# One decoder layer on eight cores: the V projection is issued between the steps of the Q/K projection and norm instead of behind them

## The chip, the cores and the metric

The kernel runs on the 8 cores of one Trainium2 chip. Each core computes two of the sixteen sequences, with no traffic between cores. The metric is the device time of the slowest core in microseconds (us), lower is better.

## The reference

One layer of a hybrid decoder in float32, for x of shape (16, 2048, 1024). Only the second step is touched by the change.

```python
x = x + 0.5 * swiglu(rms_norm(x, ffn1_norm), ffn1_w1, ffn1_w3, ffn1_w2)
h = rms_norm(x, mix_norm)
aq, ak, av, hq, hf, hi, hg = split(h @ w_in, [512, 512, 512, 512, 512, 512, 512])
aq = partial_rope(rms_norm(aq per head of 64, q_norm))      # 8 heads, 16 of 64 columns rotated
ak = partial_rope(rms_norm(ak per head of 64, k_norm))
A = dilated_attention(aq, ak, av)      # patterns (128,1), (512,4), (2048,16)
R = hgrn2(hq, hf, hi, hg)              # 4 heads, chunks of 64
x = x + concat(A, R) @ w_out
x = x + 0.5 * swiglu(rms_norm(x, ffn2_norm), ffn2_w1, ffn2_w3, ffn2_w2)
```

## The kernel before

A core goes through its two sequences one after the other. For each it runs the first FFN in two halves of 1024 tokens (`ffn`), the attention in two halves of four heads (`attention_half`), the recurrence (`hgrn`), the output projection (`wout`) and the second FFN. The residual of 2048 tokens and the normed, transposed activations `hTm` stay on chip; weights come in by DMA from the POOL queue.

Nothing is scheduled at run time. `Prog.op` records each instruction with the keys it reads and writes; each engine then executes its instructions in the order in which they were recorded, and `emit` puts a semaphore wait in front of each that needs another engine's result. `Prog` also keeps a rough clock of its own (`dur`, `eng_free`, `last_end`), which the recurrence already uses to choose between Python generators; the attention does not use it in the kernel before.

`attention_half` begins with three weight loads (L452 to L454: Q, K and V columns of `w_in` for four heads). Then comes the part that is called the projection stage here; it occurs four times, once for each half of each sequence. It has two sections, one behind the other:

- Q/K section, 16 token tiles `tt` of 128. `qk_mm(tt)` (L462) is eight accumulating matmuls of 512 columns into one PSUM bank (ps0 to ps5 in turn). `qk_X(tt)` forms the norm's factors: a square on ACT (L472) into `qn`, a sum on DVE (L474), a square root on ACT (L476), a reciprocal on DVE (L478). `qk_Y(tt)` applies them on DVE: multiply by the factors (L488), by the gains (L490), four products and two sums for the rotation (L497 to L503), while ACT copies the unrotated columns (L505). Then PE transposes the tile (L508, four matmuls into ps6 or ps7) and ACT copies it to `qkT` (L510). The order in the program is mm(tt+2), X(tt+1), Y(tt). `qn`, `qr` and `rt` have two slots each, taken from the memory of the third V array, which is not written yet.
- V section, 3 x 16 tiles. For each of three token orders (plain, every 4th, every 16th) and each of 16 tiles, eight matmuls of 256 columns (L541) go into one of six banks, and ACT (L548) and DVE (L550) take turns to cast the tile into `Vaug`. Ahead of it DVE fills the ones in `Vaug` (L524).

The attention proper (`stage_S`, L604, and what follows) needs `qkT` and `Vaug`.

The functions that the diff touches:

Of the kernel before, what the change touches and what calls it, by code (L numbers as in the profile page):

```python
# [8 lines left out]
F32 = mybir.dt.float32  # L9
BF16 = mybir.dt.bfloat16  # L10
# [175 lines left out]
class Rot:  # L186
# [4 lines left out]
    def next(self):  # L191
        it = self.items[self.i % len(self.items)]
        self.i += 1
        return it

def build(stage=3, dbg=False, nseq=2):
# [21 lines left out]
    with ExitStack() as st:  # L219
# [10 lines left out]
        rt = sb("rt", [128, 1, 4, 64], F32)  # L230
# [5 lines left out]
        def carve(off, shape, dt):  # L236
            n = int(np.prod(shape[1:]))
            nb = n * (4 if dt == F32 else 2)
            assert off % 4 == 0 and off + nb <= ARENA_BYTES, (off, shape)
            a = arena[:, off // 2:(off + nb) // 2]  # L240
            if dt == F32:
                a = a.bitcast(F32)
            if len(shape) == 3:
                a = a.rearrange("p (a b) -> p a b", b=shape[2])
            elif len(shape) == 4:
                a = a.rearrange("p (a b c) -> p a b c", b=shape[2], c=shape[3])
            elif len(shape) == 5:
                a = a.rearrange("p (a b c d) -> p a b c d", b=shape[2], c=shape[3], d=shape[4])
            return a

        hTm = hTb.rearrange("p (k t) -> p k t", t=2048)
# [9 lines left out]
        A0 = 32768  # L261
        xn_m = [carve(A0 + i * 2048, [128, 1024], BF16) for i in range(2)]
        o = A0
        wqk = carve(o, [128, 8, 512], BF16); o += 8192
# [2 lines left out]
        Vaug = []  # L267
        for b in range(3):
            Vaug.append(carve(o, [128, 16, 2, 192], BF16)); o += 12288
        rden = carve(o, [128, 512], F32); o += 2048  # L270
        o += 2048
        pt = [carve(A0 + i * 1024, [128, 512], BF16) for i in range(6)]
        VA2 = A0 + 8192 + 4096 + 16384 + 2 * 12288
        qn2 = [carve(VA2 + i * 2048, [128, 512], F32) for i in range(2)]
        qr2 = [carve(VA2 + 4096 + i * 1024, [128, 512], BF16) for i in range(2)]
        rt2 = [carve(VA2 + 6144 + i * 1024, [128, 4, 64], F32) for i in range(2)]
        qn_a = carve(o, [128, 512], F32); o += 2048
        sq_a = qn_a
        qr_a = carve(o, [128, 512], BF16); o += 1024
        assert o <= ARENA_BYTES, o  # L280
        o = A0
        wi = carve(o, [128, 8, 512], BF16); o += 8192
# [24 lines left out]
        for i in range(4):  # L307
# [12 lines left out]
        p = Prog(nc)  # L320
        PSK = lambda b, h=None: [("ps", b)]
# [5 lines left out]
             reads=["cf"], writes=["lbt0"])  # L327
        p.op("dve", lambda e: e.tensor_tensor(out=lbt[:, 4:8], in0=cf[:, LBL + 4:LBL + 8], in1=cf[:, LBL:LBL + 4], op=ALU.subtract),
             reads=["cf"], writes=["lbt1"])
# [110 lines left out]
        rot_full = Rot([0, 1, 2, 3, 4, 5])  # L440
        rot_half = Rot([(b, 0) for b in range(6)])
# [4 lines left out]
        def hslot(bh):  # L446
            b, h = bh
            return psf[b][:, h * 256:(h + 1) * 256]

        def attention_half(hf):  # L450
# [5 lines left out]
            qbank = {}  # L456

            def qk_mm(tt):
                bk = rot_full.next()
                qbank[tt] = bk  # L460
                for kc in range(8):
                    p.op("pe", lambda e, kc=kc: e.matmul(psf[bk][:, :], lhsT=hTm[:, kc, tt * 128:(tt + 1) * 128], rhs=wqk[:, kc, :],  # L462
                                                       start=(kc == 0), stop=(kc == 7)),
                         reads=[("hTm", tt), ("wqk", 0), ("wqk", 1)], writes=PSK(bk))

            def qk_X(tt):
                bk = qbank[tt]
                sl = tt % 2
                qn_s = qn2[sl]
                qn3 = qn_s.rearrange("p (h d) -> p h d", d=64)  # L470
                kqn = ("qn", sl)
                p.op("act", lambda e: e.activation(out=qn_s[:, :], in_=psf[bk][:, :], func=AF.Square, scale=0.125),  # L472
                     reads=PSK(bk), writes=[kqn])
                p.op("dve", lambda e: e.tensor_reduce(out=ss8[:, sl, :], in_=qn3, axis=AX.X, op=ALU.add),  # L474
                     reads=[kqn], writes=[("ss8", sl)])
                p.op("act", lambda e: e.activation(out=rs8[:, sl, :], in_=ss8[:, sl, :], func=AF.Sqrt, bias=EPS, scale=1.0),  # L476
                     reads=[("ss8", sl)], writes=[("rs8", sl)])
                p.op("dve", lambda e: e.reciprocal(out=rs8[:, sl, :], in_=rs8[:, sl, :]), reads=[("rs8", sl)], writes=[("rs8", sl)])  # L478

            def qk_Y(tt):  # L480
# [26 lines left out]
                for j in range(4):  # L507
# [2 lines left out]
                p.op("act", lambda e: e.copy(out=qkT[:, :, tt * 128:(tt + 1) * 128], in_=psb[tb][:, 0:4, :]),  # L510
                     reads=[("ps", 6 + tb)], writes=[("qkT", tt)])

            qk_mm(0)
            qk_mm(1)
            qk_X(0)
            for tt in range(16):
                if tt + 2 < 16:
                    qk_mm(tt + 2)
                if tt + 1 < 16:
                    qk_X(tt + 1)  # L520
                qk_Y(tt)
            p.retire(["qn", "qr", "rt"])
            for b in range(3):
                p.op("dve", lambda e, b=b: e.memset(Vaug[b][:, :, :, 64:128], 1.0), writes=[("Va", b, "ones")])  # L524
            for b in range(3):
                Vv = Vaug[b].rearrange("p t a (k d) -> p t a k d", d=64)
                for tile in range(16):
                    if b == 0:
                        tok = lambda kc, tile=tile: hTm[:, kc, tile * 128:(tile + 1) * 128]
                        rk_ = [("hTm", tile)]  # L530
                    elif b == 1:
                        rho, j = tile // 4, tile % 4
                        s0 = 512 * j + rho
                        tok = lambda kc, s0=s0: hTm[:, kc, s0:s0 + 509:4]
                        rk_ = [("hTm", 4 * j + i) for i in range(4)]
                    else:
                        tok = lambda kc, tile=tile: hTm[:, kc, tile:tile + 2033:16]
                        rk_ = allhT
                    bh = rot_half.next()
                    for kc in range(8):  # L540
                        p.op("pe", lambda e, kc=kc, bh=bh, tok=tok: e.matmul(hslot(bh), lhsT=tok(kc), rhs=wv[:, kc, :], start=(kc == 0), stop=(kc == 7)),  # L541
                             reads=rk_ + [("wv", 0)], writes=PSK(*bh))
                    src = hslot(bh).rearrange("p (a k d) -> p a k d", a=2, k=2, d=64)
                    dst = Vv[:, tile, :, 0:3:2, :]
                    eng = "act" if evi[0] % 2 == 0 else "dve"
                    evi[0] += 1
                    if eng == "act":
                        p.op("act", lambda e, src=src, dst=dst: e.copy(out=dst, in_=src), reads=PSK(*bh), writes=[("Va", b, tile)])  # L548
                    else:
                        p.op("dve", lambda e, src=src, dst=dst: e.tensor_copy(out=dst, in_=src), reads=PSK(*bh), writes=[("Va", b, tile)])  # L550
            p.retire(["wqk", "wv", "qn", "qr"])
            allq = [("qkT", tt) for tt in range(16)]
            items = []
# [94 lines left out]
            for idx in range(len(items) + L):  # L648
                if idx < len(items) and items[idx][0] == "g":
                    stage_S(items[idx][1], states[idx])  # L650
                if idx >= L:
                    it = items[idx - L]
# [239 lines left out]
        for seq in range(nseq):  # L892
            for g in range(8):
                p.op("sp", lambda e, g=g, seq=seq: e.dma_start(out=resid[:, 2 * g:2 * g + 2, :], in_=x_v[:, seq * 16 + 2 * g:seq * 16 + 2 * g + 2, :]),
                     writes=[("res", 2 * g), ("res", 2 * g + 1)], dma=True)
# [3 lines left out]
            if stage >= 2:  # L899
# [11 lines left out]
                if dbg and seq == 0:  # L911
                    p.op("sp", lambda e: e.dma_start(out=dbg_mixed[:, :, :], in_=mixedT[:, :, :]),
                         reads=[("mixedT", h, b) for h in range(12) for b in range(4)], dma=True)
                wout(ffn_norm=(stage >= 3))
                p.retire(["woA", "woB", "mixedT"])
                if stage == 2:
                    for tt in range(16):
                        p.op("sp", lambda e, tt=tt, seq=seq: e.dma_start(out=out_v[:, seq * 16 + tt, :], in_=resid[:, tt, :]),
                             reads=[("res", tt)], dma=True)
# [47 lines left out]
def run(inputs, stage=3, dbg=False, cores=NCORES, trace=False):  # L967
    key = (stage, dbg)
    if key not in _NC_CACHE:
        _NC_CACHE[key] = build(stage, dbg)  # L970
    nc = _NC_CACHE[key]
    cf, cb = make_consts(inputs)
    x = np.ascontiguousarray(np.asarray(inputs["x"], np.float32)).reshape(NCORES, TOK, D)
    shared = {
        "cf": cf, "cb": cb,
        "w_in": np.ascontiguousarray(np.asarray(inputs["w_in"], np.float32)[0]),
        "w_out": np.ascontiguousarray(np.asarray(inputs["w_out"], np.float32)[0]),
    }
    for n in ("ffn1_w1", "ffn1_w3", "ffn1_w2", "ffn2_w1", "ffn2_w3", "ffn2_w2"):
        shared[n] = np.ascontiguousarray(np.asarray(inputs[n], np.float32)[0])  # L980
    in_maps = [dict(shared, x=x[i]) for i in range(cores)]
    res = run_bass_kernel_spmd(nc, in_maps, core_ids=list(range(cores)), **({"trace": True} if trace else {}))
    return res
# [6 lines left out]
```

How the kernel before makes its waits and increments, by code:

```python
        def run(e, eng):  # L148
            waited = {}
            for o in per[e]:
                deps = list(o.deps)
                if o in extra_wait:
                    deps.append(extra_wait[o])
                need = {}
                for d in deps:
                    if d.dma:
                        s, v = d.dsem, d.dval
                    else:
                        s, v = esem[d.eng], d.cnt
                    key = id(s)
                    if waited.get(key, 0) >= v:
                        continue
                    if key not in need or need[key][1] < v:
                        need[key] = (s, v)
                for key, (s, v) in need.items():
                    eng.wait_ge(s, v)
                    waited[key] = v
                ins = o.fn(eng)
                if o.dma:
                    ins.then_inc(o.dsem, 16)
                elif o.flag:
                    ins.then_inc(esem[e], 1)
            last = {}
            for o in per[e]:
                if o.dma:
                    last[id(o.dsem)] = (o.dsem, o.dval)
            for key, (s, v) in last.items():
                if waited.get(key, 0) < v:
                    eng.wait_ge(s, v)
```

## Time and profile before

| | us |
|---|---|
| median of two runs | 4300.43 (4297.04 to 4303.83) |
| the profiled execution | 4317.4 |
| its span on the slowest core (core 2) | 4315.8 |
| spans of the eight cores | 4267.2 to 4315.8 |
| PE busy | 3341.8 (77%) |
| DVE busy | 1344.0 (31%) |
| ACT busy | 1127.9 (26%) |
| one projection stage (first of four, 618.48 to 757.05) | 138.57 |

All rows are of core 2. Times in a row are microseconds from the start of the span unless marked ns. An engine's row carries, in brackets, how long the engine sat idle before it and which instruction or DMA ended that. PEclk is the TensorE clock that was granted, as a share of 2.4 GHz: 1.00 is 2.4 GHz, 0.50 is 1.2 GHz, and a value between them is a stretch with both.

### The profile page before, as it was taken

The numbers are of one execution on the slowest core, as the hardware profiler recorded it, in microseconds if no ns is written. First come the engines' busy times: TensorE is split into PE (matmuls) and PEld (weight loads), VectorE is DVE, ScalarE is ACT, GpSimd is POOL, SyncE is SP. The second block draws the span as 40 slices with busy tenths as digits, with TensorE's granted clock in tenths as the row PEclk, the third lists the DMA queues.
The fourth block names the chain that finished last, engine by engine and source line by source line (L and its number), as shares of the span: only waits on it lengthen the run. The fifth ranks groups of instructions, "written<-read, shape, count | busy, mean of one in ns | idle before, by whom it ended". The sixth has DMA issues, their size and how long they took to land.

```text
span 4315.8 us, 48464 instructions; the slowest of 8 cores (4267.2 to 4315.8 us)
## 1 busy us (share of the span) xinstructions
PE 3341.8 (77%) x16752; PEld 1608.1 (37%) x16752; DVE 1344.0 (31%) x2755; ACT 1127.9 (26%) x2154; POOL 208.3 (5%) x238
## 2 busy tenths in 40 slices
PE   6989867857765566989979898678587655579899
PEld 3334424425322222444434344254253222234344
DVE  2121234344334442122121212343432344421211
ACT  2111112433434431111011111134233444212010
POOL 1001000000000000101001010000000000011010
PEclk9889977567576677999989999885675776789999
DMA  9518210010030004728277281100101200056371
GB/s 179 67 20 113 30 15 1 1 15 1 7 36 8 1 10 59 103 54 117 53 160 95 31 111 20 15 1 1 15 1 18 25 8 1 10 78 92 80 104 49
DMA packets 258989, 194.63 MB, mean 45 GB/s; under 512 B 29120, under 2 KB 227904, under 8 KB 258752
## 3 DMA queue, kind: packets, MB, share of 16 engines
q0 software_dynamic: 249504, 157.30, 27.8%
q1 hardware_dynamic: 9248, 34.23, 2.2%
q8 instruction: 141, 2.31, 0.2%
q14 instruction: 96, 0.79, 0.1%
HBM read 332.02 MB, written 16.78 MB: 81 GB/s over the span
## 4 chain that ended last, share of the span: by engine, by line
PE 68%; DVE 11%; issue 7%; ACT 7%; DMA 6%; DVEq 0%; ACTq 0%; POOL 0%; SPq 0%; POOLq 0%
PE ps L416 15%; PE ps L388 13%; PE ps L393 13%; PE ps L628 5%; PE ps L724 5%; DMA hTb<-ffn_w 4%; PE ps L541 4%; PE ps L604 4%; PE ps L880 3%; PE ps L351 1%; DVE arena L346 1%; PE ps L668 1%; DMA arena<-w_in 1%; DVE arena L490 1%; DVE arena L488 1%
## 5 line engine op out<-in xcount | busy, mean ns | idle before, releaser
L388 PE MATMUL ps<-hTb 128*128 128x512 bf16 x2816 | 686.0, 388 | 36.7 <-DMA hTb<-ffn_w 36.7
L393 PE MATMUL ps<-hTb 128*128 128x512 bf16 x2816 | 676.5, 384 | 4.9 <-DMA hTb<-ffn_w 4.8
L416 PE MATMUL ps<-arena 128*128 128x512 bf16 x2816 | 644.1, 391 | 0.0
L401 DVE TENSOR_TENSOR arena<-arena,ps 128x512 bf16<-128x512 f32 x352 | 242.0, 688 | 1046.7 <-PE ps L393 1005.3
L399 ACT ACTIVATE arena<-ps 128x512 f32<-128x512 f32 x352 | 210.2, 597 | 1024.5 <-PE ps L388 1002.6
L388 PEld LDWEIGHTS ps<-hTb 128*128 128x128 bf16 x2816 | 279.0, 99 | 383.2 <-issue 81.0
L416 PEld LDWEIGHTS ps<-arena 128*128 128x128 bf16 x2816 | 280.8, 100 | 343.5 <-issue 55.0
L393 PEld LDWEIGHTS ps<-hTb 128*128 128x128 bf16 x2816 | 277.6, 99 | 350.2 <-issue 43.6
L628 PE MATMUL ps<-arena 128*128 128x128 bf16 (+1 forms) x1968 | 255.4, 307 | 84.7 <-DVE arena L617 43.1
L340 ACT ACTIVATE arena<-resid 128x1024 bf16<-128x1024 f32 x96 | 100.9, 1051 | 608.1 <-DVE rs L345 182.7
L351 PE MATMUL ps<-cb_sb,arena 128*128 128x128 bf16 x768 | 73.8, 254 | 234.8 <-DVE arena L346 234.8
L420 DVE SCALAR_TENSOR_TENSOR resid<-ps,resid 128x512 f32<-128x512 f32 x128 | 88.5, 691 | 524.5 <-PE ps L416 524.5
L462 PE MATMUL ps<-arena,hTb 128*128 128x512 bf16 x512 | 187.7, 536 | 61.8 <-DMA arena<-w_in 61.8
L610 ACT ACTIVATE arena<-ps 128x512 bf16<-128x512 f32 x320 | 177.3, 572 | 220.7 <-PE ps L604 194.9
L724 PE MATMUL ps<-hTb,arena 128*128 128x512 bf16 x768 | 232.1, 461 | 0.0
L628 PEld LDWEIGHTS ps<-arena 128*128 128x128 bf16 x1968 | 154.2, 136 | 200.2 <-issue 200.2
L799 PE MATMUL ps<-arena 64*128 64x128 bf16 x256 | 61.9, 248 | 201.0 <-DVE arena L791 110.0
L604 PE MATMUL ps<-arena 64*128 64x256 bf16 (+1 forms) x768 | 212.7, 389 | 1.4 <-DVE arena L550 1.4
L541 PE MATMUL ps<-arena,hTb 128*128 128x256 bf16 x1536 | 175.3, 279 | 0.0
L541 PEld LDWEIGHTS ps<-arena,hTb 128*128 128x128 bf16 x1536 | 165.4, 120 | 9.3
L617 DVE TENSOR_TENSOR arena<-arena,cb_sb 128x512 bf16<-128x512 bf16 x240 | 101.6, 425 | 208.9 <-ACT arena L610 206.2
L508 PE MATMUL ps<-cb_sb,arena 128*128 128x128 bf16 x256 | 31.8, 264 | 170.3 <-DVE arena L503 170.3
(103 smaller groups left out, 2700.1 us busy)
## 6 DMA issues: line engine op xcount, KB each, us to landing
hTb<-ffn_w POOLq DMA_DIRECT2D x176, 512.0 KB, 9.1
arena<-ffn_w POOLq DMA_DIRECT2D x16, 2816.0 KB, 25.4
resid<-x SPq DMA_DIRECT2D x16, 1024.0 KB, 22.0
out<-resid SPq DMA_DIRECT2D x32, 512.0 KB, 2.6
arena<-w_in POOLq DMA_DIRECT2D x12, 512.0 KB, 8.4
arena<-w_in POOLq DMA_DIRECT2D x24, 256.0 KB, 7.2
arena<-w_out POOLq DMA_DIRECT2D x4, 1024.0 KB, 8.2
arena<-w_in POOLq DMA_DIRECT2D x2, 1024.0 KB, 8.2
```

The source lines that it names most:

```text
L388: p.op("pe", lambda e, kc=kc, b1=b1, cc=cc, th=th, slot=slot: e.matmul(psf[b1][:, :], lhsT=w1s[slot][:, kc, cc * 128:(cc + 1) * 128], rhs= ...
L393: p.op("pe", lambda e, kc=kc, b3=b3, cc=cc, th=th, slot=slot: e.matmul(psf[b3][:, :], lhsT=w3s[slot][:, kc, cc * 128:(cc + 1) * 128], rhs= ...
L399: p.op("act", lambda e, b1=b1, si=si: e.activation(out=sg[si][:, :], in_=psf[b1][:, :], func=AF.Silu), reads=PSK(b1), writes=[("sg", si)])
L401: p.op("dve", lambda e, b3=b3, si=si, c=c, th=th: e.tensor_tensor(out=gT[:, c, th * 512:(th + 1) * 512], in0=sg[si][:, :], in1=psf[b3][:, ...
L416: p.op("pe", lambda e, c=c, bk=bk, t=t, dh=dh: e.matmul(psf[bk][:, :], lhsT=gT[:, c, t * 128:(t + 1) * 128], rhs=w2sb[:, c, dh * 512:(dh + ...
L462: p.op("pe", lambda e, kc=kc: e.matmul(psf[bk][:, :], lhsT=hTm[:, kc, tt * 128:(tt + 1) * 128], rhs=wqk[:, kc, :], start=(kc == 0), stop=( ...
L541: p.op("pe", lambda e, kc=kc, bh=bh, tok=tok: e.matmul(hslot(bh), lhsT=tok(kc), rhs=wv[:, kc, :], start=(kc == 0), stop=(kc == 7)), reads= ...
L604: p.op("pe", lambda e, kap=kap, qap=qap, col=col, nq=nq: e.matmul(pS[:, col:col + nq], lhsT=kap, rhs=qap, start=True, stop=True), reads=rk ...
L610: p.op("act", lambda e: e.activation(out=pt[k][:, 0:tot], in_=pS[:, 0:tot], func=AF.Exp, scale=0.125), reads=PSK(sbk), writes=[("pt", k)])
L628: p.op("pe", lambda e, oap=oap, lhs=lhs, a=a, b_=b_, off=off, first=first: e.matmul(oap, lhsT=lhs, rhs=pt[k][:, off + a:off + b_], start=f ...
L724: p.op("pe", lambda e, kc=kc, bk=bk, i=i: e.matmul(psf[bk][:, :], lhsT=wqfg2[wsl][:, kc, i, :], rhs=hTm[:, kc, cols], start=(kc == 0), sto ...
L880: p.op("pe", lambda e, kc=kc, bk=bk, tt=tt, wsb=wsb: e.matmul(psf[bk][:, :], lhsT=mixedT[:, kc, tt * 128:(tt + 1) * 128], rhs=wsb[:, kc, : ...
```

## The change

The two sections become two generators that yield after each step (one `qk_mm`, one X, one Y, or one V tile). A loop takes a step from the generator whose last recorded instruction ends earlier on the rough clock, so that V tiles are recorded between the Q/K steps. To make this possible:

- PSUM is divided: Q/K uses ps0 to ps2, V uses ps3 to ps5 (each had all six before).
- `qn`, `qr` and `rt` leave the third V array, which is now written at the same time, for memory that the attention uses later.
- The fill of ones comes ahead of both.
- A Q/K matmul counts as 0.22 on the rough clock; other PE instructions count 0.12, and DVE and ACT instructions 0.5.

```diff
-        VA2 = A0 + 8192 + 4096 + 16384 + 2 * 12288
-        qn2 = [carve(VA2 + i * 2048, [128, 512], F32) for i in range(2)]
-        qr2 = [carve(VA2 + 4096 + i * 1024, [128, 512], BF16) for i in range(2)]
-        rt2 = [carve(VA2 + 6144 + i * 1024, [128, 4, 64], F32) for i in range(2)]
+        qn2 = [qn_a, carve(RDEN_OFF, [128, 512], F32)]
+        qr2 = [qr_a, carve(OLDPT_OFF, [128, 512], BF16)]
+        rt2 = [carve(OLDPT_OFF + 1024, [128, 4, 64], F32), rt[:, 0, :, :]]
...
             def qk_mm(tt):
-                bk = rot_full.next()
+                bk = tt % 3
...
-                         reads=[("hTm", tt), ("wqk", 0), ("wqk", 1)], writes=PSK(bk))
+                         reads=[("hTm", tt), ("wqk", 0), ("wqk", 1)], writes=PSK(bk), dur=0.22)
...
-            qk_mm(0)
-            qk_mm(1)
-            qk_X(0)
-            for tt in range(16):
-                if tt + 2 < 16:
-                    qk_mm(tt + 2)
-                if tt + 1 < 16:
-                    qk_X(tt + 1)
-                qk_Y(tt)
-            p.retire(["qn", "qr", "rt"])
+            def qk_gen():
+                qk_mm(0)
+                yield
+                qk_mm(1)
+                yield
+                qk_X(0)
+                yield
+                for tt in range(16):
+                    if tt + 2 < 16:
+                        qk_mm(tt + 2)
+                        yield
+                    if tt + 1 < 16:
+                        qk_X(tt + 1)
+                        yield
+                    qk_Y(tt)
+                    yield
+
             for b in range(3):
                 p.op("dve", lambda e, b=b: e.memset(Vaug[b][:, :, :, 64:128], 1.0), writes=[("Va", b, "ones")])
-            for b in range(3):
+            rot_v = Rot([(3, 0), (4, 0), (5, 0)])
+
+            def v_gen():
+              for b in range(3):
...
-                    bh = rot_half.next()
+                    bh = rot_v.next()
...
+                    yield
+
+            live = [[qk_gen(), 0.0], [v_gen(), 0.0]]
+            while live:
+                it = min(live, key=lambda x_: x_[1])
+                try:
+                    next(it[0])
+                    it[1] = p.last_end
+                except StopIteration:
+                    live.remove(it)
+            p.retire(["qn", "qr", "rt"])
```

What this does to the order is the same in all four stages. In the changed kernel the V matmuls are on L551, and their casts on L558 (ACT) and L560 (DVE).

PE before, from the first transposes of a stage (ps6, ps7 hold transposes, ps0 to ps5 Q/K tiles):

```order
L508 MATMUL ps6<-cb_sb,arena 128x128 x4
L462 MATMUL ps3<-arena,hTb 128x512 x8
L508 MATMUL ps7<-cb_sb,arena 128x128 x4
L462 MATMUL ps4<-arena,hTb 128x512 x8
L508 MATMUL ps6<-cb_sb,arena 128x128 x4
L462 MATMUL ps5<-arena,hTb 128x512 x8
```

PE in the changed kernel, from the same transposes (ps3 to ps5 now hold V tiles):

```order
L508 MATMUL ps6<-cb_sb,arena 128x128 x4
L551 MATMUL ps3<-arena,hTb 128x256 x8
L462 MATMUL ps0<-arena,hTb 128x512 x8
L551 MATMUL ps4<-arena,hTb 128x256 x8
L551 MATMUL ps5<-arena,hTb 128x256 x8
L551 MATMUL ps3<-arena,hTb 128x256 x8
L508 MATMUL ps7<-cb_sb,arena 128x128 x4
L551 MATMUL ps4<-arena,hTb 128x256 x8
L462 MATMUL ps1<-arena,hTb 128x512 x8
```

Between two groups of transposes stand now four V tiles beside the one Q/K tile. Six V tiles stand ahead of the first transposes, four in each of the next ten cycles and two in the eleventh; from the twelfth group of transposes on the order is the old one.

DVE before, from the end of Y(0) to the start of Y(1):

```order
L503 TENSOR_TENSOR arena<-arena 128x8x8
L474 TENSOR_REDUCE ss8<-arena 128x8
L478 RECIPROCAL rs8<-rs8 128x8
L488 TENSOR_TENSOR arena<-ps1,rs8 128x512
L490 TENSOR_TENSOR arena<-arena,cf_sb 128x512
```

DVE in the changed kernel, the same place:

```order
L503 TENSOR_TENSOR arena<-arena 128x8x8
L560 CAST arena<-ps4 128x2x2x64
L474 TENSOR_REDUCE ss8<-arena 128x8
L478 RECIPROCAL rs8<-rs8 128x8
L560 CAST arena<-ps3 128x2x2x64
L488 TENSOR_TENSOR arena<-ps1,rs8 128x512
L490 TENSOR_TENSOR arena<-arena,cf_sb 128x512
```

A cast of the second V tile (ps4) stands ahead of the sum of X, and a cast of the fourth (ps3) ahead of Y.

ACT in the changed kernel, from the copy of the transposed tile 0 to that of tile 1 (before, the same without the two L558):

```order
L510 COPY arena<-ps6 128x4x128
L558 CAST arena<-ps3 128x2x2x64
L472 ACTIVATE arena<-ps2 128x512
L476 ACTIVATE rs8<-ss8 128x8
L558 CAST arena<-ps5 128x2x2x64
L505 CAST arena<-arena 128x8x48
L510 COPY arena<-ps7 128x4x128
```

A cast of the first V tile stands ahead of the square, and one of the third behind the square root.

## Rows read from the trace of the kernel before

**Rows 1.** The page's chain that ended last, shares of the span by line
```profile
PE ps L416 15%; PE ps L388 13%; PE ps L393 13%; PE ps L628 5%; PE ps L724 5%; DMA hTb<-ffn_w 4%; PE ps L541 4%; PE ps L604 4%; PE ps L880 3%; PE ps L351 1%; DVE arena L346 1%; PE ps L668 1%; DMA arena<-w_in 1%; DVE arena L490 1%; DVE arena L488 1%
```

**Rows 2.** Busy time by stretch: Q/K and V sections of the first and the last stage
```profile
core 2: us, PE busy (x) PEld busy (x) DVE busy (x) ACT busy (x) POOL busy (x), PEclk, DMA share, GB/s
618.50:713.80 95.30, 55.80 (x192) 21.03 (x193) 50.28 (x160) 28.48 (x63) 0.00 (x0) 0.63 0.02 4
713.80:757.05 43.25, 43.25 (x388) 40.98 (x385) 14.71 (x26) 9.53 (x25) 0.00 (x0) 0.97 0.01 1
3047.00:3142.60 95.60, 51.05 (x193) 19.96 (x194) 50.36 (x160) 29.62 (x64) 0.00 (x0) 0.71 0.03 4
3142.60:3186.50 43.90, 43.90 (x386) 41.34 (x384) 14.80 (x26) 9.52 (x25) 0.00 (x0) 0.95 0.01 1
```

**Rows 3.** Timeline of PE, first stage: start, duration, line, count [idle before, releaser]
```profile
618.48 8.11 PE L462 MATMUL ps<-arena,hTb 128*128 128x512 bf16 x24 [15.65 <-DMA arena<-w_in]
630.08 0.38 PE L508 MATMUL ps<-cb_sb,arena 128*128 128x128 bf16 x4 [3.49 <-DVE arena L503]
...
641.49 0.59 PE L508 MATMUL ps<-cb_sb,arena 128*128 128x128 bf16 x4 [1.75 <-DVE arena L503]
...
647.24 0.38 PE L508 MATMUL ps<-cb_sb,arena 128*128 128x128 bf16 x4 [2.12 <-DVE arena L503]
647.46 3.07 PE L462 MATMUL ps<-arena,hTb 128*128 128x512 bf16 x8
...
693.57 0.59 PE L508 MATMUL ps<-cb_sb,arena 128*128 128x128 bf16 x4 [2.67 <-DVE arena L503]
...
713.83 43.29 PE L541 MATMUL ps<-arena,hTb 128*128 128x256 bf16 x384
757.05 0.39 PE L604 MATMUL ps<-arena 64*128 64x256 bf16 x2
```

**Rows 4.** Timeline of DVE around one Y, first stage
```profile
644.44 0.20 DVE L478 RECIPROCAL rs<-rs 128x8 f32<-128x8 f32 x1 [0.40 <-ACT rs L476]
644.56 0.67 DVE L488 TENSOR_TENSOR arena<-ps,rs 128x512 f32<-128x512 f32 x1
...
646.87 0.23 DVE L503 TENSOR_TENSOR arena<-arena 128x64 bf16<-128x64 f32 x1
648.90 0.69 DVE L474 TENSOR_REDUCE ss<-arena 128x8 f32<-128x512 f32 x1 [1.81 <-ACT arena L472]
...
650.11 0.67 DVE L488 TENSOR_TENSOR arena<-ps,rs 128x512 f32<-128x512 f32 x1
```

**Rows 5.** Timeline of ACT in the same cycle
```profile
647.72 0.58 ACT L510 COPY arena<-ps 128x512 bf16<-128x512 bf16 x1 [1.09 <-PE ps L508]
648.20 0.60 ACT L472 ACTIVATE arena<-ps 128x512 f32<-128x512 f32 x1
```

**Rows 6.** Groups by line, first stage: count | busy us, mean ns | idle before
```profile
L550 DVE CAST arena<-ps 128x256 bf16<-128x256 f32 x23 | 9.5, 420 | 25.8 <-PE ps L541 25.8
L548 ACT CAST arena<-ps 128x256 bf16<-128x256 f32 x24 | 8.9, 373 | 33.1 <-PE ps L541 33.1
L524 DVE MEMSET arena<- 128x2048 bf16 x3 | 5.3, 1765 | 2.2 <-PE ps L508 1.5 <-issue 0.4 <-PE ps L541 0.4
```

**Rows 7.** Timeline of PE, second stage, two neighbouring Q/K tiles and the gap between
```profile
950.22 1.89 PE L462 MATMUL ps<-arena,hTb 128*128 128x512 bf16 x8
955.66 0.59 PE L508 MATMUL ps<-cb_sb,arena 128*128 128x128 bf16 x4 [3.55 <-DVE arena L503]
956.05 3.17 PE L462 MATMUL ps<-arena,hTb 128*128 128x512 bf16 x8
```

**Rows 8.** Busy time by stretch around that gap, columns as in rows 2
```profile
954.00:955.00 1.00, 0.00 (x0) 0.00 (x0) 0.90 (x6) 0.51 (x1) 0.00 (x0) 1.00 0.00 0
955.00:956.00 1.00, 0.34 (x4) 0.37 (x5) 0.41 (x3) 0.00 (x0) 0.00 (x0) 0.61 0.00 0
956.00:957.00 1.00, 1.00 (x6) 0.44 (x4) 0.00 (x0) 0.66 (x2) 0.00 (x0) 0.50 0.00 0
957.00:958.00 1.00, 1.00 (x4) 0.34 (x3) 0.47 (x1) 0.43 (x1) 0.00 (x0) 0.50 0.00 0
958.00:959.00 1.00, 1.00 (x4) 0.26 (x2) 0.60 (x3) 0.21 (x1) 0.00 (x0) 0.68 0.00 0
959.00:960.00 1.00, 0.22 (x2) 0.00 (x0) 0.90 (x2) 0.00 (x0) 0.00 (x0) 1.00 0.00 0
```

More of the change, by code:

```diff
@@ L269, in build @@
             Vaug.append(carve(o, [128, 16, 2, 192], BF16)); o += 12288
+        RDEN_OFF = o
         rden = carve(o, [128, 512], F32); o += 2048
+        OLDPT_OFF = o
         o += 2048
         pt = [carve(A0 + i * 1024, [128, 512], BF16) for i in range(6)]
-        VA2 = A0 + 8192 + 4096 + 16384 + 2 * 12288
-        qn2 = [carve(VA2 + i * 2048, [128, 512], F32) for i in range(2)]
-        qr2 = [carve(VA2 + 4096 + i * 1024, [128, 512], BF16) for i in range(2)]
-        rt2 = [carve(VA2 + 6144 + i * 1024, [128, 4, 64], F32) for i in range(2)]
         qn_a = carve(o, [128, 512], F32); o += 2048
-        sq_a = qn_a
         qr_a = carve(o, [128, 512], BF16); o += 1024
+        qn2 = [qn_a, carve(RDEN_OFF, [128, 512], F32)]
+        qr2 = [qr_a, carve(OLDPT_OFF, [128, 512], BF16)]
+        rt2 = [carve(OLDPT_OFF + 1024, [128, 4, 64], F32), rt[:, 0, :, :]]
         assert o <= ARENA_BYTES, o
```

## The prediction

> **What bounds the kernel now.** I read the chain that ended last first: three quarters of it is FFN matmul, and of the projection stage it holds the V matmuls (L541, 4%) and the DVE steps L488 and L490 at 1% each [rows 1]. So the stage has two different limits, and busy time by stretch shows them side by side: in the Q/K section of 95.3 us PE is busy 55.8 and DVE 50.3, nobody is full, and the granted clock is 0.63; in the V section of 43.25 us PE is busy throughout at 0.97 [rows 2]. The last stage has the same shape. The PE timeline shows why the Q/K section is slow. Each group of transposes waits for L503, the end of Y, and groups follow each other by 5.75 us (641.49 to 647.24) [rows 3]. In that cycle: transposes, copy, square (648.20), sum (648.90), Y from 650.11 [rows 4, 5]. It is a ring through four engines, and PE's matmuls lie in its idle part. The whole stage takes 757.05 - 618.48 = 138.57 us, four times.
>
> The change puts the V matmuls into that idle time. PE is idle about 2 us in such a cycle, so there is something to win. What has to be asked is what the ring waits for once V's casts stand inside it.
>
> **The ring after the change, at the full clock.** I take the cycle with four V tiles and count from the end of Y (L503).
> - The transposes start 0.14 later: L503 ends at 646.87 + 0.23 = 647.10, they start at 647.24 [rows 3, 4]. The next matmul starts 0.22 behind.
> - A V tile: 43.25 us hold 48 tiles at a clock of 0.97, so 6% or 2.6 us ran at half and cost 1.3; (43.25 - 1.3) / 48 = 0.88 [rows 2]. A Q/K tile at full clock: 1.89 [rows 7].
> - PE's queue to the next transposes: 0.22 + 0.88 (first V) + 1.89 (Q/K) + 3 x 0.88 = 5.63.
> - DVE has the cast of the fourth V tile ahead of Y. It can start about 0.10 after the matmuls (L503 to transposes gave 0.14) and takes 0.42 [rows 6]. Y from L488 to the end of L503 takes 647.10 - 644.56 = 2.54 [rows 4].
> - The cycle: 0.14 + 5.63 + 0.10 + 0.42 + 2.54 = 8.83 us.
>
> Nothing of this overlaps. The next transposes stand in PE's queue behind the fourth V tile and wait for Y; Y stands in DVE's queue behind the cast of the fourth V tile; and no further V tile stands on PE between them. PE therefore idles 0.10 + 0.42 + 2.54 + 0.14 = 3.2 us per cycle with V work left to do. The X steps are the next to be late: the cast of the second V tile holds up the sum until 0.14 + 0.22 + 0.88 + 1.89 + 0.88 + 0.10 + 0.42 = 4.53, Y could follow 1.21 later (648.90 to 650.11 [rows 4]) at 5.74, and the cast of the fourth tile ends at 6.29. So X is hidden by 0.55 only; taking the fourth tile's cast away would win no more than that.
>
> **The clock.** After gaps of this length the trace shows what happens. PE worked at 950.22 with a full-rate tile of 1.89, idled 3.55, and worked again from 955.66 [rows 7]. The granted clock was 1.00 before, fell near the end of the gap, was 0.50 through 956 and 957, and back at 1.00 from 959 [rows 8]. PE was at half for 0.34 + 2.0 + 0.64 = 3.0 us, which cost 1.5; the tile took 3.17 for 1.89. That row is nearly the case of a new cycle, so I take 1.5 per gap. Bounds: nothing where the fall misses the work, and 5.6 where all of PE's 5.63 runs at half.
>
> **The stage, part by part.**
> - Up to the first transposes, 11.6 us before (618.48 to 630.08 [rows 3]). Now the three Q/K tiles (8.11) and, behind them on ACT, the cast of the fifth V tile ahead of the second square: 8.11 + 5 x 0.88 + 0.10 + 0.37 [rows 6] = 13.0. Square to L488 1.91 (648.20 to 650.11 [rows 4, 5]), one DVE cast 0.42, Y 2.54, 0.14: 18.0.
> - Ten cycles of 8.83: 88.3.
> - The eleventh, with two V tiles, goes by X: 4.53 + 1.21 + 2.54 = 8.3.
> - From the twelfth transposes on the old order remains: 713.83 - 693.57 = 20.3 [rows 3].
> - Sum at the full clock 134.9, against 138.57: a gain of 3.7. The clock takes 11 gaps x 1.5 = 16.5. Net 12.8 us longer per stage, 51 us for four.
>
> Edits that I put at nothing: the fill of ones (5.3 us of DVE, [rows 6]) moves from the V section, where PE had no gap, into the wait of 15.65 for the weights [rows 3]. V falls from six banks to three; the fourth V tile reuses the bank of the first, whose cast on ACT starts at 1.34 and ends at 1.71, while the fourth tile starts at 4.75. If every one of 42 tiles waited for a cast it would be 42 x 0.5 = 22 us per stage, and it can't be less than zero. The V weights are now needed some 3.4 us after the first matmul instead of 95; they are the third of three loads, of which two took 15.65 us of waiting, so the bound is 0 to 7.8 us per stage, and I take 0 because the three were issued together. The new places of `qn`, `qr`, `rt` add no instruction.
>
> One page of the Trainium skill speaks for the change: Perfetto Trace Analysis, Optimization Strategy, says that where the most contended engine changes between regimes, interleaving them may improve the time. By it PE would become the limit of the merged stage, with some 16 x 2.1 + 48 x 0.88 = 76 us for 138.57. The rows above do not bear this out for this order of instructions; what is left of it is the first rival.
>
> The profiled execution took 4317.4, 1.6 more than its span: 4317.4 + 51 = 4368. It lies 17 above the median of the runs shown, 4300.4; against that the forecast is **4351 us**, 1.2% more.
>
> **Rivals.**
> 1. The overlap comes about: V's casts cost the ring only their own length. A cycle is then 5.75 + 0.42 + 0.37 = 6.5, the stage 18.0 + 11 x 6.5 + 20.3 = 110, minus 28.5 x 4 = 114: 4186 us, 2.6% faster. For it: PE and DVE each idle 40% of the section [rows 2]. Against: the order of PE and DVE, by which PE's 5.63 and Y follow each other. 8%.
> 2. The ring is as I say, but the clock stays up over the gaps: minus 3.7 x 4 = 15, 4286 us. For it: PE works longer at a stretch between gaps than in the Q/K section. Against: rows 8, where a gap of the same length was enough. 12%.
> 3. The clock stays down: PE's granted clock returns only late in a cycle, as a gap of 3.2 us comes in every one. If all PE work ran at half, 11 x 5.6 - 3.7 = 58 x 4 gives 4532; if it returns for the last third of it (3.7 per gap), 37 x 4 = 148: 4448 us. It decides, that is passes 2% (86 us, or 21.5 per stage), from (21.5 + 3.7) / 11 = 2.3 per gap. For it: the first Q/K section had a granted clock of only 0.63, so it ran mostly at half [rows 2]. Against: there PE had under 4 us of work between gaps, here over 5, and in rows 8 the clock came back after 3 us of work. 14%.
>
> **How the numbers follow.** The forecast with 0.4 to 2.2 per gap (4303 to 4383) has 66%. Two per cent, about what a measurement of this kernel can tell from no change, is 4214 to 4386. Faster by more: rival 1, 8%, slightly less for its near end, 7%. Slower by more: rival 3, 14%. Within: the rest, 79%. The range runs from 4280, a little under rival 2, to 4400, which is 2.6 per gap, and leaves out rival 1 and most of rival 3, some 18%.
>
> **What would show it.** In the changed profile the transposes (L508) should be released by DVE L503 after gaps of about 3.2 us and follow each other by 10 to 10.5 us in ten cycles of a stage, with the clock at half for part of each. The V casts on DVE should wait for PE and the sum L474 should come right behind them, no longer released by the square. The stage should last about 151 us and the twelfth to sixteenth tiles should look as before. Cycles near 6.5 us, or V matmuls running while DVE works on Y, would make the forecast wrong in its step on the ring; cycles near 8.8 or above 12, in its step on the clock.

## The result, and the profile after

The changed kernel takes 1.0114 times as long as the kernel before, with a 95% interval of 1.0067 to 1.0162. On the 4300.43 us of before that is 4349.5 us; the forecast was 4351.
Profiled executions differ by more than the change: the first projection stage starts at 592.95 here, at 618.48 before and at 580.97 to 588.90 in the seven runs below (each on its slowest core), though nothing ahead of it differs. So stages are compared, each from its first matmul to the first one of the attention proper. On core 2 the four now last 150.47, 150.66, 151.80 and 152.07 us, before 138.57, 138.45, 138.30 and 139.10. The differences, 11.90 + 12.21 + 13.50 + 12.97, are 50.6 us; 51 were forecast. The two spans differ by 59.5 (4375.3 against 4315.8); the other 8.9 lie outside the stages.

The chain by line of the page, to be read beside [rows 1]:

```profile
PE ps L416 14%; PE ps L393 12%; PE ps L388 12%; DMA hTb<-ffn_w 6%; PE ps L649 5%; PE ps L745 5%; PE ps L551 5%; PE ps L625 4%; PE ps L901 3%; PE ps L462 3%; DMA arena<-w_in 1%; PE ps L351 1%; DVE arena L346 1%; PE ps L689 1%; DVE arena L490 1%
```

The Q/K matmuls (L462) now stand on the chain with 3%; in [rows 1] the stage was there with the V matmuls and two DVE steps alone.

Busy time of the changed kernel by stretch, the first stage and in it the ten cycles with four V tiles, columns as in [rows 2]:

```profile
592.95:743.42 150.47, 97.68 (x577) 64.49 (x577) 59.11 (x184) 36.08 (x87) 0.00 (x0) 0.81 0.01 2
609.96:713.43 103.47, 71.41 (x441) 50.10 (x442) 39.00 (x120) 24.48 (x60) 0.00 (x0) 0.83 0.00 1
```

Both sections' work is now in one stretch, but PE is busy 71.41 of 103.47 us (69%), at 0.83. The timeline of PE shows the head, one cycle and the end of the stage, to be read beside [rows 3]:

```profile
592.95 3.57 PE L462 MATMUL ps<-arena,hTb 128*128 128x512 bf16 x8 [17.19 <-DMA arena<-w_in]
...
609.96 0.38 PE L508 MATMUL ps<-cb_sb,arena 128*128 128x128 bf16 x4 [4.52 <-DVE arena L503]
...
641.43 0.58 PE L508 MATMUL ps<-cb_sb,arena 128*128 128x128 bf16 x4 [3.25 <-DVE arena L503]
641.81 1.91 PE L551 MATMUL ps<-arena,hTb 128*128 128x256 bf16 x8
643.51 2.46 PE L462 MATMUL ps<-arena,hTb 128*128 128x512 bf16 x8
645.81 2.78 PE L551 MATMUL ps<-arena,hTb 128*128 128x256 bf16 x24
651.72 0.58 PE L508 MATMUL ps<-cb_sb,arena 128*128 128x128 bf16 x4 [3.13 <-DVE arena L503]
...
713.43 0.58 PE L508 MATMUL ps<-cb_sb,arena 128*128 128x128 bf16 x4 [3.25 <-DVE arena L503]
...
722.98 0.45 PE L508 MATMUL ps<-cb_sb,arena 128*128 128x128 bf16 x4 [4.30 <-DVE arena L503]
...
743.42 1.88 PE L625 MATMUL ps<-arena 64*128 64x256 bf16 x8
```

Each group of transposes (L508) waits for the end of Y, and after 3.13 or 3.25 us without work the first V tile takes 1.91 and the Q/K tile 2.46. In a cycle with the clock up they take 1.04 and 1.89 (first rows of the second experiment). DVE in the same cycle, with the square on ACT in the first row, to be read beside [rows 4]:

```profile
644.08 0.60 ACT L472 ACTIVATE arena<-ps 128x512 f32<-128x512 f32 x1
646.95 0.42 DVE L560 CAST arena<-ps 128x256 bf16<-128x256 f32 x1 [5.78 <-PE ps L551]
647.29 0.68 DVE L474 TENSOR_REDUCE ss<-arena 128x8 f32<-128x512 f32 x1
648.37 0.20 DVE L478 RECIPROCAL rs<-rs 128x8 f32<-128x8 f32 x1 [0.40 <-ACT rs L476]
648.70 0.42 DVE L560 CAST arena<-ps 128x256 bf16<-128x256 f32 x1
649.04 0.68 DVE L488 TENSOR_TENSOR arena<-ps,rs 128x512 f32<-128x512 f32 x1
...
651.35 0.23 DVE L503 TENSOR_TENSOR arena<-arena 128x64 bf16<-128x64 f32 x1
```

The cast of the second V tile waits 5.78 us for PE; the sum (L474), whose square on ACT ended at 644.08 + 0.60 = 644.68, comes behind it at 647.29. In [rows 4] the sum was released by the square. Y (L488) follows the cast of the fourth tile. Busy time around the gap, to be read beside [rows 8]:

```profile
641.00:642.00 1.00, 0.57 (x5) 0.56 (x6) 0.17 (x1) 0.00 (x0) 0.00 (x0) 0.62 0.00 0
642.00:643.00 1.00, 1.00 (x7) 0.71 (x5) 0.00 (x0) 0.59 (x1) 0.00 (x0) 0.50 0.00 0
...
644.00:645.00 1.00, 1.00 (x5) 0.39 (x4) 0.00 (x0) 0.68 (x2) 0.00 (x0) 0.67 0.00 0
645.00:646.00 1.00, 1.00 (x7) 0.55 (x6) 0.00 (x0) 0.00 (x0) 0.00 (x0) 1.00 0.00 0
...
650.00:651.00 1.00, 0.00 (x0) 0.00 (x0) 0.90 (x4) 0.40 (x1) 0.00 (x0) 1.00 0.00 0
651.00:652.00 1.00, 0.28 (x4) 0.31 (x5) 0.58 (x4) 0.11 (x1) 0.00 (x0) 0.74 0.00 0
```

The granted clock comes back in the microsecond from 644 (0.67), is 1.00 from 645 to the gap, and falls again as the gap ends (0.74). The work behind each gap begins at half.

### The profile page after: what moved, and what is told of

The parts are those of the page before. It is cut to its first block, busy times and chain, and to the rows that moved or that the text cites. A ratio compares the mean times of both kernels' runs of the same rounds, so it can differ in the third digit from the quotient of the medians.

```text
span 4375.3 us, 48230 instructions; the slowest of 8 cores (4330.3 to 4375.3 us)
## 1 busy us (share of the span) xinstructions
PE 3331.0 (76%) x16752; PEld 1617.0 (37%) x16752; DVE 1340.0 (31%) x2755; ACT 1122.9 (26%) x2154; POOL 208.7 (5%) x238
## 3 DMA queue, kind: packets, MB, share of 16 engines
q8 instruction: 141, 2.31, 0.2%
## 4 chain that ended last, share of the span: by engine, by line
PE 69%; DVE 11%; DMA 7%; issue 7%; ACT 6%; DVEq 0%; ACTq 0%; POOL 0%; SPq 0%; POOLq 0%
PE ps L416 14%; PE ps L393 12%; PE ps L388 12%; DMA hTb<-ffn_w 6%; PE ps L649 5%; PE ps L745 5%; PE ps L551 5%; PE ps L625 4%; PE ps L901 3%; PE ps L462 3%; DMA arena<-w_in 1%; PE ps L351 1%; DVE arena L346 1%; PE ps L689 1%; DVE arena L490 1%
## 5 line engine op out<-in xcount | busy, mean ns | idle before, releaser
L388 PE MATMUL ps<-hTb 128*128 128x512 bf16 x2816 | 683.3, 387 | 54.5 <-DMA hTb<-ffn_w 54.5
L393 PE MATMUL ps<-hTb 128*128 128x512 bf16 x2816 | 669.6, 381 | 6.1 <-DMA hTb<-ffn_w 6.1
L416 PE MATMUL ps<-arena 128*128 128x512 bf16 x2816 | 629.7, 385 | 0.0
L388 PEld LDWEIGHTS ps<-hTb 128*128 128x128 bf16 x2816 | 278.0, 99 | 398.4 <-issue 78.3
L393 PEld LDWEIGHTS ps<-hTb 128*128 128x128 bf16 x2816 | 276.0, 98 | 348.2 <-issue 22.1
L416 PEld LDWEIGHTS ps<-arena 128*128 128x128 bf16 x2816 | 277.5, 99 | 332.6 <-issue 18.2
L551 PE MATMUL ps<-arena,hTb 128*128 128x256 bf16 x1536 | 221.2, 305 | 0.0
L462 PE MATMUL ps<-arena,hTb 128*128 128x512 bf16 x512 | 165.3, 480 | 68.1 <-DMA arena<-w_in 68.1
L508 PE MATMUL ps<-cb_sb,arena 128*128 128x128 bf16 x256 | 34.3, 280 | 214.4 <-DVE arena L503 214.4
L551 PEld LDWEIGHTS ps<-arena,hTb 128*128 128x128 bf16 x1536 | 177.7, 126 | 32.8 <-issue 3.0
```

The costliest lines, as they stand in the source:

```text
L388: p.op("pe", lambda e, kc=kc, b1=b1, cc=cc, th=th, slot=slot: e.matmul(psf[b1][:, :], lhsT=w1s[slot][:, kc, cc * 128:(cc + 1) * 128], rhs= ...
L393: p.op("pe", lambda e, kc=kc, b3=b3, cc=cc, th=th, slot=slot: e.matmul(psf[b3][:, :], lhsT=w3s[slot][:, kc, cc * 128:(cc + 1) * 128], rhs= ...
L416: p.op("pe", lambda e, c=c, bk=bk, t=t, dh=dh: e.matmul(psf[bk][:, :], lhsT=gT[:, c, t * 128:(t + 1) * 128], rhs=w2sb[:, c, dh * 512:(dh + ...
```

## The experiments

All ratios are to the kernel before. The theory has two parts: V's casts stand in DVE's queue ahead of the steps that the next transposes wait for, so PE's matmuls and Y follow each other (the ring); and the clock falls in the gap that this leaves, which costs another 1.5 us per cycle. The rivals are the fewer PSUM banks and new places of the buffers, a clock that plays no part, and X instead of Y as the step that is late.

**1. The sections again one behind the other.** Banks, places and the early fill of ones stay as changed.

```diff
-            live = [[qk_gen(), 0.0], [v_gen(), 0.0]]
-            while live:
...
+            for _ in qk_gen():
+                pass
+            for _ in v_gen():
+                pass
```

> The changed kernel with the two generators run one behind the other: bank split (3 + 3), new buffer places and early fill of ones stay, only the interleaving is undone. Theory (the ring: Y waits for the cast of the fourth V tile, the transposes wait for Y, and the clock falls in each gap): the stage is back at 138 to 139 us, ratio to before 0.998 to 1.002. Rival (the split of the banks or the new places cost the time): the V section grows beyond 44 us by up to 22, or the Q/K cycle beyond 5.75; the ratio stays at 1.01.

Measured: 0.9992 (0.9982 to 1.0002). PE's timeline in the first stage:

```profile
591.73 0.38 PE L508 MATMUL ps<-cb_sb,arena 128*128 128x128 bf16 x4 [3.38 <-DVE arena L503]
...
597.39 0.38 PE L508 MATMUL ps<-cb_sb,arena 128*128 128x128 bf16 x4 [2.22 <-DVE arena L503]
...
675.02 43.38 PE L551 MATMUL ps<-arena,hTb 128*128 128x256 bf16 x384
718.34 0.39 PE L621 MATMUL ps<-arena 64*128 64x256 bf16 x2
```

The cycle shown takes 5.66 again (5.75 in [rows 3]), and 48 V tiles on three banks take 43.32 us; in [rows 2] they took 43.25 on six. Banks and places cost nothing that can be measured with this order, and in the changed kernel's first stage no wait stands ahead of a V matmul. So the whole difference is the order.

**2. The gap filled with work that nobody needs.** Ahead of each of the first eleven groups of transposes, PE gets 22 matmuls of 256 columns, into the bank that the next V tile overwrites. Everything else is the changed kernel.

```diff
+                if tt <= 10:
+                    db = rot_v.items[rot_v.i % 3][0]
+                    for kc in range(NFILL):
+                        p.op("pe", lambda e, kc=kc: e.matmul(psf[db][:, 0:256], lhsT=hTm[:, kc % 8, 0:128], rhs=wv[:, kc % 8, :], start=(kc == 0), stop=(kc == NFILL - 1)),
+                               reads=[("hTm", 0), ("wv", 0)], writes=PSK(db), dur=0.0)
```

> The changed kernel with 22 matmuls of 256 columns added ahead of each of the first eleven transposes, into the bank that the next V tile overwrites; PE works 2.4 us more per cycle, in its gap. Theory: the ring does not lengthen, the gap of PE shrinks from 3.2 to about 0.8 us, the granted clock stays at 1.00, and a cycle takes 8.8 instead of 10.3 us; the stage about 135 us, ratio to the changed kernel 0.985 (to before 0.995 to 1.0). Rival 1 (the clock is not what the extra 1.5 us per cycle is): cycles stay at 10.3. Rival 2 (PE is the bound): cycles grow by up to 2.4 us, ratio to before 1.03.

Measured: 0.9975 (0.9958 to 0.9992), faster than the changed kernel by 1 - 0.9975 / 1.0114 = 1.4% (0.9 to 1.9% by both intervals) with 22 x 11 x 4 = 968 matmuls more. Its PE timeline (L511 is the filling, L514 the transposes, L557 V, L463 Q/K), and busy time of one cycle and of nine:

```profile
619.82 0.38 PE L514 MATMUL ps<-cb_sb,arena 128*128 128x128 bf16 x4 [0.73 <-DVE arena L504]
620.04 1.04 PE L557 MATMUL ps<-arena,hTb 128*128 128x256 bf16 x8
620.91 1.89 PE L463 MATMUL ps<-arena,hTb 128*128 128x512 bf16 x8
622.64 2.78 PE L557 MATMUL ps<-arena,hTb 128*128 128x256 bf16 x24
625.26 2.57 PE L511 MATMUL ps<-arena,hTb 128*128 128x256 bf16 x22
628.66 0.38 PE L514 MATMUL ps<-cb_sb,arena 128*128 128x128 bf16 x4 [0.84 <-DVE arena L504]
```

```profile
619.82:628.66 8.84, 8.00 (x66) 6.39 (x67) 3.89 (x12) 2.44 (x6) 0.00 (x0) 1.00 0.01 2
611.08:690.23 79.15, 72.07 (x594) 58.79 (x595) 35.10 (x108) 22.05 (x54) 0.00 (x0) 1.00 0.00 1
```

The transposes still wait for the end of Y: the ring is what it was. But from the second cycle on the granted clock is 1.00, and these nine cycles take 79.15 / 9 = 8.79 each; the changed kernel's ten take 103.47 / 10 = 10.35. The difference, 1.55 before rounding, is what the clock cost per cycle. (The first cycle, behind a gap of 2.12 us that the filling left, still took 10.54 us, with 3.56 for the Q/K tile.)

**3. DVE's casts behind the next Y.** The order on PE and ACT stays word for word; V's casts on DVE are held back and recorded behind the DVE steps of the Y that followed them.

```diff
                     qk_Y(tt)
+                    flush()
...
-                        p.op("dve", lambda e, src=src, dst=dst: e.tensor_copy(out=dst, in_=src), reads=PSK(*bh), writes=[("Va", b, tile)])
+                        pend.append((bh[0], cast))
```

> The changed kernel with the casts of V on DVE recorded behind the next Y instead of ahead of it; the order on PE and ACT is unchanged, instruction by instruction. Theory: Y no longer waits for the V tiles; ring of transposes 0.14, copy and the cast of the first V tile to 1.7, square to Y 1.9, Y 2.5 = 6.2 to 6.5 us, PE's 5.6 beside it, gaps under 1 us, clock at 1.00 in the cycles; the stage 104 to 110 us, ratio to before 0.968 to 0.975. Rival 1 (PE or PSUM bound, or the banks): cycles stay near 10. Rival 2 (only the clock matters, the ring does not): cycles of 8.8, ratio 0.995.

The four executions were too few for an interval (the profiled one took 4208.60 us, the lowest 4179.22), so the same kernel ran again:

> The kernel of the late casts once more, for an interval. Theory: ratio to before 0.970 to 0.976 from a stage of 109 us (29 us less, four times, of 4300). Rival: as before, 0.995 or more.

Measured then: 0.9725 (0.9690 to 0.9760). DVE's timeline, and busy time over eight cycles, of the first of the two runs (L571 is V's cast):

```profile
626.18 0.23 DVE L503 TENSOR_TENSOR arena<-arena 128x64 bf16<-128x64 f32 x1
626.33 0.75 DVE L571 CAST arena<-ps 128x256 bf16<-128x256 f32 x2
628.99 0.69 DVE L474 TENSOR_REDUCE ss<-arena 128x8 f32<-128x512 f32 x1 [1.92 <-ACT arena L472]
...
630.20 0.64 DVE L488 TENSOR_TENSOR arena<-ps,rs 128x512 f32<-128x512 f32 x1
```

```profile
614.08:664.86 50.78, 45.28 (x353) 35.64 (x353) 30.11 (x98) 19.59 (x48) 0.00 (x0) 1.00 0.00 1
```

The sum is released by the square again, as in [rows 4], and both casts lie in a part of the cycle where DVE has nothing else to do. A cycle takes 50.78 / 8 = 6.35 with the same four V tiles in it, the gaps on PE are down to 0.57 to 1.04, the granted clock is 1.00, and the stage lasts 109.4 us (582.11 to 691.53). So it was the place of the casts on DVE that made the ring long.

**4. Three V tiles to each Q/K tile, all casts behind Y's steps.** A fixed order over all sixteen tiles takes the place of the rough clock, and the casts on ACT are held back as well; `flush()` stands inside `qk_Y`, behind ACT's copy of the unrotated columns and ahead of the transposes.

```diff
                 p.op("act", lambda e: e.copy(out=qr3[:, :, 16:64], in_=qn3[:, :, 16:64]), reads=[kqn], writes=[("qr", sl, 2)])
+                flush()
                 tb = rot_T.next()
...
-            while live:
-                it = min(live, key=lambda x_: x_[1])
...
+            for tt in range(16):
+                for _ in range((tt + 2 < 16) + (tt + 1 < 16)):
+                    next(gq_)
+                for _ in range(3):
+                    next(gv_)
+                next(gq_)
```

> Order written by rule: for each of the 16 Q/K tiles three V tiles on PE ahead of the transposes, and their three casts (DVE and ACT in turn) recorded behind the DVE and ACT steps of Y, ahead of the transposes. Theory: cycle 5.8 to 6.0 us, as in the Q/K section of before, PE 4.6 us of it; first transposes at 12 to 15 us, the stage 100 to 105 us, ratio to before 0.962 to 0.970, better than the late casts alone. Rival: the casts on ACT ahead of the copy of the transposed tile lengthen the ring by 0.4 to 0.8 us per tile: the stage 106 to 112.

Measured: 0.9594 (0.9558 to 0.9630). PE's timeline with one row of ACT, and busy time over eleven cycles (L511 transposes, L561 V, L464 Q/K, L569 V's casts on ACT, L513 ACT's copy of the transposed tile):

```profile
604.17 0.38 PE L511 MATMUL ps<-cb_sb,arena 128*128 128x128 bf16 x4 [0.90 <-DVE arena L505]
604.39 1.89 PE L464 MATMUL ps<-arena,hTb 128*128 128x512 bf16 x8
606.12 2.78 PE L561 MATMUL ps<-arena,hTb 128*128 128x256 bf16 x24
609.79 0.38 PE L511 MATMUL ps<-cb_sb,arena 128*128 128x128 bf16 x4 [0.89 <-ACT arena L569]
610.27 0.59 ACT L513 COPY arena<-ps 128x512 bf16<-128x512 bf16 x1 [0.37 <-PE ps L511]
```

```profile
598.54:660.57 62.03, 52.04 (x397) 38.12 (x398) 39.31 (x127) 24.23 (x60) 0.00 (x0) 1.00 0.00 1
```

The cycle is 62.03 / 11 = 5.64, the stage 94.4 us (587.68 to 682.10). The tail of four or five cycles without V work, 20.4 us of the changed kernel, is gone. The stage came out shorter than the 100 to 105 that I expected: the first transposes stand at 598.54 - 587.68 = 10.86 us, not at 12 to 15, and the cycle lies under 5.8. The casts on ACT ahead of the copy of the transposed tile did not lengthen it: behind them the copy still waits for PE (0.37 at 610.27). The transposes at 609.79 do not need the cast L569 that the row names; the last step of Y (L505) ended 0.24 ahead of them, and 0.25 ahead of those at 604.17.

**5. X ahead of V's casts.** X is recorded right behind Y, so that on DVE the sum stands ahead of the casts; PE's order stays that of the changed kernel. This tests the step "X is hidden by 0.55 only".

```diff
-                    if tt + 2 < 16:
-                        qk_mm(tt + 2)
+                    if tt == 0:
+                        qk_mm(2)
                         yield
                     if tt + 1 < 16:
                         qk_X(tt + 1)
                         yield
+                    if tt > 0 and tt + 2 < 16:
+                        qk_mm(tt + 2)
+                        yield
```

> The changed kernel with X (square, sum, square root, reciprocal) recorded right behind the Y before it, ahead of the four V tiles; PE's order unchanged, both DVE casts now between X and Y. Theory: X was hidden behind the fourth V tile by 0.55 us, the cast of that tile still stands ahead of Y, so the cycle stays at 10.2 to 10.5 us and the ratio to the changed kernel at 0.995 to 1.005 (to before 1.008 to 1.015). Rival (the sum that waits behind the second cast is what lengthens the ring): cycles fall by 1 us or more, the ratio to before at or under 1.00.

Measured: 1.0104 (1.0070 to 1.0138), as the changed kernel. DVE's timeline (L563 is V's cast):

```profile
629.98 0.20 DVE L478 RECIPROCAL rs<-rs 128x8 f32<-128x8 f32 x1 [0.41 <-ACT rs L476]
632.80 0.42 DVE L563 CAST arena<-ps 128x256 bf16<-128x256 f32 x1 [2.62 <-PE ps L554]
634.55 0.43 DVE L563 CAST arena<-ps 128x256 bf16<-128x256 f32 x1 [1.32 <-PE ps L554]
634.89 0.68 DVE L488 TENSOR_TENSOR arena<-ps,rs 128x512 f32<-128x512 f32 x1
```

The factors are ready at 629.98 + 0.20 = 630.18, and Y starts 4.71 us later, behind two casts that wait for PE. Getting X done early gains nothing while the casts stand ahead of Y.

**6. Experiment 4 with X two tiles ahead.** X(tt+2) is recorded behind the DVE steps of Y(tt) and ahead of its transposes, which become a function of their own; so no transposes and no copy stand between one Y and the next.

```diff
+            qk_X(0)
+            qk_X(1)
+            for tt in range(16):
+                if tt + 2 < 16:
+                    qk_mm(tt + 2)
+                for _ in range(3):
+                    next(gv_)
+                qk_Y(tt)
+                if tt + 2 < 16:
+                    qk_X(tt + 2)
+                qk_T(tt)
```

> Three V tiles per Q/K tile with late casts, and in addition the X of tile tt+2 recorded behind the DVE steps of Y(tt) and ahead of its transposes and their copy, so that the square no longer stands behind that copy on ACT. Theory: the ring without transposes and copy is square and sum and Y, 1.9 + 2.5 plus a cast, 4.8 to 5.1 us, beside 4.6 us of PE; stage 82 to 88 us, ratio to before 0.943 to 0.952. Rival (PE or DVE is full already at three tiles per cycle): cycles stay at 5.6, ratio 0.96.

Measured: 0.9475 (0.9436 to 0.9514), the fastest of all: 5.3% less than before, and 1 - 0.9475 / 1.0114 = 6.3% less than the changed kernel. PE's timeline and busy time over thirteen cycles (L515 transposes, L548 V, L464 Q/K):

```profile
607.75 0.38 PE L515 MATMUL ps<-cb_sb,arena 128*128 128x128 bf16 x4 [0.35 <-DVE arena L505]
607.97 1.89 PE L464 MATMUL ps<-arena,hTb 128*128 128x512 bf16 x8
609.70 2.78 PE L548 MATMUL ps<-arena,hTb 128*128 128x256 bf16 x24
612.32 0.39 PE L515 MATMUL ps<-cb_sb,arena 128*128 128x128 bf16 x4
612.76 1.67 PE L464 MATMUL ps<-arena,hTb 128*128 128x512 bf16 x7
```

```profile
593.53:656.28 62.75, 60.00 (x461) 45.66 (x469) 46.24 (x150) 28.55 (x72) 0.00 (x0) 1.00 0.01 1
```

PE is busy 60.00 of 62.75 us at 1.00, and every second group of transposes waits for nothing. A cycle is 62.75 / 13 = 4.83, the stage 81.4 us (582.47 to 663.87). The stage lies just under the 82 to 88 that I expected. Here PE is nearly the bound: in most cycles the time that it idles is nothing or 0.35 to 0.47 us.

## Why the mechanism of the prediction was right, and which of its steps failed

The direction and the mechanism came out as forecast: the ring through V's casts, and the clock behind its gap. Two steps failed.

- **The bound of 2%.** I called it about what can be told from no change, so that the slowdown of 1.2% that I forecast counted as none (79% on "within"). The measured interval, 0.67% to 1.62%, does not hold 0: a slowdown of 1.14% was told from no change.
- **The head, 18.0 us up to the first transposes.** This is the mis-sized term of the sum. It measured 17.01, 17.17, 17.99 and 16.38 in the four stages; the reason stands below.

That the four stages together came so near the forecast (50.6 for 51) is in part luck. The four heads took 3.45 us less than forecast, the four stretches of ten cycles (103.47, 103.56, 103.78 and 105.90 for 103.3) 3.51 more. And 4349.5 for a forecast of 4351 is closer than the interval, 4329 to 4370, can show.

The first stage, part by part:

| part | forecast, us | measured, us |
|---|---|---|
| up to the first transposes | 18.0 | 609.96 - 592.95 = 17.01 |
| ten cycles | 88.3 + 10 x 1.5 = 103.3 | 713.43 - 609.96 = 103.47 |
| the eleventh | 8.3 + 1.5 = 9.8 | 722.98 - 713.43 = 9.55 |
| the tail | 20.3 | 743.42 - 722.98 = 20.44 |
| sum | 151.4 | 150.47 |

- **The ring, 8.83 at the full clock.** Shown. The second experiment, whose ring is that of the changed kernel, has 8.79. The idle part of 3.2 measured 3.13 to 3.30 in the ten cycles of the first stage, released by L503 each time. The third experiment shows the cause: with the casts behind Y the same PE work goes through in 6.35.
- **The clock, 1.5 per gap.** Shown: 1.55 by the second experiment. The rows of the cycle at 641 say the same: from the transposes to the second V tile 645.81 - 641.43 = 4.38 us passed, in the second experiment 622.64 - 619.82 = 2.82, which is 1.56 less. In the fourth stage it was more, 105.90 / 10 - 8.79 = 1.80: one cycle there took 11.65, with 3.62 for the Q/K tile. The gap and the two rates of [rows 7, 8], taken from Q/K work, carried over to the merged cycle. This term alone made the sign: without it the stage was forecast at 134.9, and the second experiment has 136.1 (582.97 to 719.07) and is 0.25% faster than before.
- **X hidden by 0.55.** Agrees with the fifth experiment, where X done early changed nothing. The trace gives the margin: in [rows 4] Y starts 0.12 behind the start of the reciprocal (644.44, 644.56). In the changed kernel the reciprocal starts at 648.37, so Y could have started at 648.49; it started at 649.04, which is 0.55 later.
- **Edits put at nothing.** Banks, places and fill: shown by the first experiment, whose interval reaches from -0.18% to +0.02%. The V weights: no wait stands ahead of a V matmul (L551) anywhere in the first stage, while 22 us and 7.8 us were the bounds for banks and weights.
- **The head, 18.0.** I took 8.11 for three Q/K tiles from [rows 3]. In the changed kernel the three occupy PE for 3.36, 1.73 and 1.72 (from each start to the next tile's), 6.81 in all: the V tile behind the first took 1.31, and the next Q/K tile was at 1.89, so the clock was up from there. The five V tiles took 4.64 for 4.40. That makes 1.06 less, where 0.99 was found. In the third stage, where that V tile still took 1.91, the head measured 17.99.
- **What the forecast did not cover.** The profiled execution grew by 59.5, of which 8.9 lie outside the stages. FFN matmuls (L388) waited 54.5 us for weights, 36.7 before. In profiles of kernels with the same FFN this wait was 39.6 in the fifth experiment, 48.1 in the fourth and 53.7 in the third, so it does not follow the change; why it varies was not looked into. The ratio, 1.14% for a forecast of 1.2%, shows no lasting part of it.
- **A reading without weight.** I put three quarters of the chain that ended last down to FFN matmuls. In [rows 1] their lines L416, L388 and L393 have 15, 13 and 13%, 41% in all. No term of the sum rests on it.

The rivals: the overlap (rival 1, 6.5 per cycle) did not come about in the changed kernel, but its number was about right for what stands behind it, 6.35 once the casts moved. A clock that stays up (rival 2, 4286 us) is what the second experiment brought about: 0.9975 of 4300 is 4290. A clock that stays down (rival 3) decides from 2.3 per gap; it was 1.55.

The Trainium skill (Perfetto Trace Analysis, Optimization Strategy) says that where the most contended engine changes between regimes, interleaving them may improve the time. In this case the change as made did not, at 1.0114; with the casts behind Y it did, at 0.9725. The sixth experiment, with 81.4 us per stage, comes near the 76 that I had estimated for that rule.

Not tried: the change's own loop with other costs. Its rough durations are not far off (8 x 0.12 = 0.96 for a V tile that takes 0.88, 0.5 for a cast of 0.42), so I expect the fault in the rule by which it chooses, which takes no account of who waits on DVE; no run shows that.

## What to carry to other kernels

Where independent work is filled into a dependent chain, look first at what it puts on the engines that work for the chain, each of which executes in recorded order. Here V's casts on DVE had to stand behind the chain's steps, not ahead: the same PE order gave +1.1% or -2.75%, by the place of 24 casts per stage. For ACT this is not shown by itself, as experiments 4 and 6 moved its casts together with other changes. Count a gap of PE like those of 3.1 us here twice, once as idle time and once by what the clock takes from the work behind it. Before the order is tuned further, see from which engine's end the waiting group is released, and what stands ahead of that step on its engine.

## What the runs showed that I had not expected

Useless work made the program faster: 968 matmuls more, and 1.4% less time than the changed kernel, since the granted clock was 1.00 in nine of the first stage's ten cycles, in place of 0.83. And gaps of 0.79 to 1.24 us in every cycle of the fourth experiment, and of 0.35 to 0.47 in about every second of the sixth, left it at 1.00 over the stretches shown, while behind gaps of 3.1 to 3.3 us the Q/K tile took 2.31 to 2.90 us for 1.89 in nine of the ten cycles of the changed kernel's first stage (3.07 in the first, behind 4.52 us).
